# Attention biases and the query reversal: from VectorE operations on the scores to products with the anti-diagonal matrix on TensorE

**Trace summary.** The page is one execution under the profiler, slowest core; times in us unless marked ns, Lnnn a source line. Parts: engine busy times, 40 slices in busy tenths (PEclk is TensorE's granted clock), DMA queues, the critical chain, the costliest instruction groups (busy, mean ns, idle before and its releaser), DMA issues.

```text
span 2692.6 us, 45777 instructions
## 1 busy us (share of the span) xinstructions
PE 2652.2 (98%) x19280; PEld 2391.9 (89%) x19280; DVE 1685.1 (63%) x2923; ACT 469.2 (17%) x918; POOL 51.2 (2%) x72
## 2 busy tenths in 40 slices
PE   6999999999999999999999999999999999999999
PEld 1399999999997877777778999999999999999999
DVE  3687867786785666666655537566566654556643
ACT  0231211121211222222220002111111111122211
POOL 0000000000000000000000000000000000000000
PEclk9999999999999999999999999999999999999999
DMA  9856755575556233333354546555555454455542
GB/s 387 307 167 203 233 178 194 176 245 190 174 169 197 82 114 113 113 113 113 113 203 157 163 151 185 161 169 174 158 180 161 151 162 138 148 158 160 163 141 79
DMA packets 381818, 453.85 MB, mean 169 GB/s; under 512 B 20596, under 2 KB 351848, under 8 KB 380648
## 3 DMA queue, kind: packets, MB, share of 16 engines
q1 hardware_dynamic: 351520, 356.69, 42.7%
q0 software_dynamic: 19520, 75.50, 7.8%
q10 hardware_dynamic: 10632, 19.51, 2.0%
HBM read 443.49 MB, written 8.19 MB: 168 GB/s over the span
## 4 chain that ended last, share of the span: by engine, by line
PE 98%; DMA 1%; DVE 0%; ACT 0%; issue 0%; SPq 0%; DVEq 0%; ACTq 0%
PE bank L583 91%; PE wide L583 5%; DMA w<-in_ada_w 1%; PE wide L586 1%; PE bank L586 0%; DVE xT L1835 0%; DVE yT L1836 0%; DVE ssq L2309 0%; ACT hT L1289 0%; ACT rs L1289 0%; DVE yT L2233 0%; ACT work L1289 0%; DVE work L2233 0%; DVE hT L1862 0%; DVE hT L2446 0%
## 5 line engine op out<-in xcount | busy, mean ns | idle before, releaser
L583 PE MATMUL bank<-hT,w 128*128 128x128 f32 (+2 forms) x6240 | 898.1, 302 | 6.1 <-ACT hT L1289 4.6
L583 PEld LDWEIGHTS bank<-hT,w 128*128 128x128 f32 x6240 | 786.0, 193 | 104.4 <-issue 89.6
L583 PE MATMUL bank<-yT,w 128*128 128x128 f32 (+1 forms) x3776 | 526.3, 299 | 1.0 <-DVE yT L2233 1.0
L583 PEld LDWEIGHTS bank<-yT,w 128*128 128x128 f32 x3776 | 493.2, 192 | 22.8 <-DVE yT L2233 1.2
L1289 ACT ACTIVATE work<-bank 128x512 f32<-128x512 f32 (+3 forms) x294 | 151.5, 522 | 1228.5 <-PE bank L583 1177.1
L583 PE MATMUL bank<-hT,work 128*128 128x128 f32 x2672 | 316.8, 275 | 0.0
L583 PEld LDWEIGHTS bank<-hT,work 128*128 128x128 f32 x2672 | 307.4, 192 | 0.0
L583 PEld LDWEIGHTS bank<-w,hT 128*128 128x128 f32 x1792 | 245.0, 191 | 19.3 <-issue 5.7
L583 PE MATMUL bank<-w,hT 128*128 128x128 f32 (+2 forms) x1792 | 261.3, 305 | 0.0
L1289 ACT ACTIVATE work<-work 128x512 f32<-128x512 f32 (+3 forms) x299 | 168.3, 569 | 275.1 <-DVE work L2083 155.5
L1926 DVE SCALAR_TENSOR_TENSOR work<-xT,silc,work 128x512 f32<-128x512 f32 x240 | 180.2, 751 | 35.1 <-DMA xT<-in_ada_w 28.3
(11 more groups left out here) (222 smaller groups left out, 2409.3 us busy)
## 6 DMA issues: line engine op xcount, KB each, us to landing
w<-in_na_ssd_w_in SPq DMA_DIRECT2D x48, 2048.0 KB, 11.4
xT<-in_ada_w POOLq DMA_DIRECT2D x64, 1024.0 KB, 8.7
w<-in_sc_w_in SPq DMA_DIRECT2D x32, 2048.0 KB, 9.3
w<-in_w_in SPq DMA_DIRECT2D x32, 2048.0 KB, 9.6
w<-in_na_ssd_w_out SPq DMA_DIRECT2D x16, 2048.0 KB, 9.3
w<-in_ada_w SPq DMA_DIRECT2D x12, 2048.0 KB, 11.8
w<-in_na_ssd_w_in SPq DMA_DIRECT2D x16, 1024.0 KB, 8.8
w<-in_sc_w_out SPq DMA_DIRECT2D x8, 2048.0 KB, 8.2
```

The costliest lines, as they stand in the source:

```text
L583: return nc.tensor.matmul(dst, lhsT, rhs, start=start, stop=stop, skip_group_check=free)
```

**Old kernel.**

| | before |
|---|---|
| median of 3 runs | 2694.91 us (2694.76 to 2699.99) |
| the profiled execution: time, span of its records | 2694.76 us, 2692.6 us |
| TensorE matmuls (PE) busy | 2652.2 us, 98% |
| TensorE weight loads (PEld) busy | 2391.9 us, 89% |
| VectorE (DVE) busy | 1685.1 us, 63% |
| ScalarE (ACT) busy | 469.2 us, 17% |
| mean granted TensorE clock | 0.996 of full speed |

**Computes.**

```python
# neighbourhood attention: 4 rows of 64 tokens, so all 256 keys are in reach
bias = rpb[:, dr_idx[None, :, None], dc_idx[:, None, :]].reshape(nh, GRID_W, kh * GRID_W)
s_lat = jnp.einsum('bqhd,bkhd->bhqk', qr, kb).astype(jnp.float32) * scale + bias.astype(jnp.float32)
s_lat = jnp.where(mask, s_lat, -jnp.inf)
s_ctx = jnp.einsum('bqhd,bkhd->bhqk', qr, k_ctx).astype(jnp.float32) * scale
pr = jax.nn.softmax(jnp.concatenate([s_lat, s_ctx], axis=-1), axis=-1).astype(v.dtype)

# chunk-band attention
scores = jnp.einsum('bhcid,bhcpd->bhcip', qc, kband).astype(jnp.float32) * (d ** -0.5)
bias = rel_table.astype(jnp.float32)[:, rel_idx]
scores = scores + bias[None, :, None]
```

**Patch.** The bias is no longer added by VectorE. TensorE adds it in PSUM: behind each score product, which now leaves its accumulation group open, stands a second product with the anti-diagonal matrix ANTI as weights and the bias rows as the moving operand, so the rows come out in natural order. The queries are written in natural order, and the outputs are read in natural order; the helper that made reversed views is gone. The wait for the bias tables moves from VectorE to TensorE, and the DMA queue now waits for the score products of the earlier heads and not for their maxima.

```diff
--- before.py
+++ after.py
@@ -485,7 +485,7 @@
 
             at = a * (2 * 465) if isinstance(a, int) else sp.snap(a * (2 * 465))
 
-            wait(sp, na_max, 4 * a)
+            wait(sp, na_sc, 4 * a)
             for h in range(2):
                 for half in range(2):
                     src = bass.AP(ins["na_rpb"].tensor, at + h * 465 + (5 - (1 - half)) * 31 - 48,
@@ -554,7 +554,7 @@
         def ch_biases(a):
             at = a * (2 * RELN) if isinstance(a, int) else sp.snap(a * (2 * RELN))
             sp.wait_ge(ch_mask, 1)
-            wait(sp, ch_max, 4 * a)
+            wait(sp, ch_sc, 4 * a)
             for h in range(2):
                 for half, n in ((0, T), (1, T - 64)):
                     src = bass.AP(ins["rel_rev"].tensor, at + h * RELN + 1 + half * 64, [[1, 64], [1, n]])
@@ -678,10 +678,12 @@
 
         def na_scores(a, h):
             pe.wait_ge(na_kq, 3 * a + 3)
+            pe.wait_ge(na_hk, a + 1)
             wait(pe, na_p, 4 * a + 2 * h)
-
             for qb in range(2):
-                mm(bank[3 + qb][:, :], qhat[:, h, qb * P:(qb + 1) * P], khat[:, h, :]).then_inc(na_sc, 1)
+                mm(bank[3 + qb][:, :], qhat[:, h, qb * P:(qb + 1) * P], khat[:, h, :], True, False)
+                rows = hankel[:, h, 2 - 2 * qb:6 - 2 * qb, :].rearrange("p a b -> p (a b)")
+                mm(bank[3 + qb][:, 0:T], ANTI, rows, False, True).then_inc(na_sc, 1)
 
         def na_transposes(a, h):
             pe.wait_ge(na_pn, 4 * a + 2 * h + 2)
@@ -1183,10 +1185,14 @@
 
         def ch_scores(a, h):
             pe.wait_ge(ch_kq, 2 * a + 2)
+            pe.wait_ge(ch_hk_in, 64 * a + 64)
             wait(pe, ch_p, 4 * a + 2 * h)
-
-            mm(bank[3][:, 0:P], q2[:, h, 0:P], k2[:, h, 0:P]).then_inc(ch_sc, 1)
-            mm(bank[3][:, P:3 * P], q2[:, h, P:T], k2[:, h, :]).then_inc(ch_sc, 1)
+            o = bank[3]
+            mm(o[:, 0:P], q2[:, h, 0:P], k2[:, h, 0:P], True, False)
+            mm(o[:, 0:P], ANTI, hank2[:, h, P:T], False, True).then_inc(ch_sc, 1)
+            o = bank[3][:, P:3 * P]
+            mm(o, q2[:, h, P:T], k2[:, h, :], True, False)
+            mm(o, ANTI, hank2[:, h, :], False, True).then_inc(ch_sc, 1)
 
         def ch_transposes(a, h):
             pe.wait_ge(ch_pn, 4 * a + 2 * h + 2)
@@ -1874,18 +1880,12 @@
         def na_softmax(a, h, link):
             for qb in range(2):
                 dve.wait_ge(na_sc, 4 * a + 2 * h + qb + 1)
-                rows = hankel[:, h, 2 - 2 * qb:6 - 2 * qb, :].rearrange("p a b -> p (a b)")
-                link(v.tensor_tensor(bank[3 + qb][:, 0:T], bank[3 + qb][:, 0:T], rows, ALU.add))
                 v.tensor_reduce(neg_max[:, qb:qb + 1], bank[3 + qb][:, :], AX.X, ALU.max, negate=True).then_inc(na_max, 1)
             for qb in range(2):
                 dve.wait_ge(na_p, 4 * a + 2 * h + qb + 1)
                 link(v.reciprocal(row_inv[:, qb:qb + 1], row_sum[:, qb:qb + 1]))
                 v.tensor_scalar(prob[:, qb, :], prob[:, qb, :], row_inv[:, qb:qb + 1], None, ALU.mult).then_inc(na_pn, 1)
 
-        def reverse(t, n):
-
-            return bass.AP(t.tensor, t.offset + P - 1, [[t.ap[0][0], P], [P, n], [-1, P]])
-
         def na_turned(a, h):
             dve.wait_ge(na_pt, 2 * a + h + 1)
             wait(dve, na_po, 2 * a + h)
@@ -1895,9 +1895,7 @@
             dve.wait_ge(na_po, 2 * a + h + 1)
             if h == 0:
                 wait(dve, y_saved, 16 * a)
-
-            blocks = lambda t: t.rearrange("p (a b) -> p a b", b=P)
-            v.tensor_tensor(blocks(yout[:, h, :]), reverse(bank[5][:, 0:T], 2), blocks(gsil[:, h, :]), ALU.mult).then_inc(na_y, 1)
+            v.tensor_tensor(yout[:, h, :], bank[5][:, 0:T], gsil[:, h, :], ALU.mult).then_inc(na_y, 1)
 
         def silu(out_, raw, sigmoid):
 
@@ -1908,7 +1906,6 @@
             dve.wait_ge(na_hk_in, 64 * a + 64)
             f = hankel.rearrange("p a b c -> p (a b) c")
             v.tensor_tensor(f, f, na_mask, ALU.add).then_inc(na_hk, 1)
-            dve.wait_ge(na_hk, a + 1)
 
         def late_part(i, c):
 
@@ -2019,9 +2016,7 @@
                 na_softmax(a, 1, link)
             sums_one(n + 3)
             dve.wait_ge(na_rs, 3 * i + 1)
-
-            blocks = lambda t: t.rearrange("p (a b) -> p a b", b=P)
-            v.scalar_tensor_tensor(out=reverse(flat(qhat), 4), in0=blocks(flat(qraw)), scalar=qg, in1=blocks(rsn[:, 0, :]), op0=ALU.mult,
+            v.scalar_tensor_tensor(out=flat(qhat), in0=flat(qraw), scalar=qg, in1=rsn[:, 0, :], op0=ALU.mult,
                                    op1=ALU.mult).then_inc(na_kq, 1)
             na_combine(i, 2, kraw[:, :, 0:T])
             if not first:
@@ -2460,12 +2455,8 @@
             v.tensor_tensor(diag, diag, LT.unsqueeze(1).broadcast_to([P, 2, P]), ALU.mult).then_inc(sb_stay, 1)
 
         def out2(a, h, po, y, base):
-
             dve.wait_ge(po, 2 * a + h + 1)
-            blocks = lambda t: t.rearrange("p (a b) -> p a b", b=P)
-            o = bank[5][:, 0:T]
-            v.tensor_tensor(blocks(chunk(yT, base + 2 * a + h)), blocks(o) if base == 0 else reverse(o, 2),
-                            blocks(g2sil[:, h, :]), ALU.mult).then_inc(y, 1)
+            v.tensor_tensor(chunk(yT, base + 2 * a + h), bank[5][:, 0:T], g2sil[:, h, :], ALU.mult).then_inc(y, 1)
 
         def sbreak(i, link):
             first = is_first(i)
@@ -2505,10 +2496,6 @@
         def ch_softmax(a, h, link):
             spans = ((0, P), (P, 3 * P))
             dve.wait_ge(ch_sc, 4 * a + 2 * h + 2)
-            dve.wait_ge(ch_hk_in, 64 * a + 64)
-            o = bank[3]
-            v.tensor_tensor(o[:, 0:P], o[:, 0:P], hank2[:, h, P:T], ALU.add)
-            link(v.tensor_tensor(o[:, P:3 * P], o[:, P:3 * P], hank2[:, h, :], ALU.add))
             for qb, (lo, hi) in enumerate(spans):
                 v.tensor_reduce(negmax2[:, qb:qb + 1], bank[3][:, lo:hi], AX.X, ALU.max,
                                 negate=True).then_inc(ch_max, 1)
@@ -2558,9 +2545,8 @@
                 out2(a, 1, ch_po, ch_y, 8)
             for n, (dst, src, g) in enumerate(((q2, q2raw, qg2), (k2, k2raw, col("k_g2")))):
                 dve.wait_ge(ch_rs, 2 * i + n + 1)
-                blocks = lambda t: t.rearrange("p (a b) -> p a b", b=P)
-                v.scalar_tensor_tensor(out=blocks(flat(dst)) if n == 1 else reverse(flat(dst), 4), in0=blocks(flat(src)),
-                                       scalar=g, in1=blocks(rs2[:, n, :]), op0=ALU.mult, op1=ALU.mult).then_inc(ch_kq, 1)
+                v.scalar_tensor_tensor(out=flat(dst), in0=flat(src), scalar=g, in1=rs2[:, n, :], op0=ALU.mult,
+                                       op1=ALU.mult).then_inc(ch_kq, 1)
             dve.wait_ge(ch_ge, i + 1)
             wait(dve, ch_y, 2 * i)
             silu(flat(g2sil), flat(g2raw), flat(g2exp)).then_inc(ch_g, 1)
```

**After the run.** The kernel now needs 0.70% more time.

| | before | after |
|---|---|---|
| median | 2696.75 us (2694.76 to 2699.99) | 2715.47 us (2713.58 to 2718.82) |
| span of the profiled execution | 2692.6 us | 2711.8 us |
| PE busy | 2652.2 us | 2670.9 us |
| PEld busy | 2391.9 us | 2409.5 us |
| DVE busy | 1685.1 us | 1667.5 us |

The ratio of the times after / before is 1.0070, with a 95% interval of 1.0058 to 1.0082. The kernel is slower by 18.7 us by the medians and by 19.2 us by the spans.

What follows compares the result with a forecast made beforehand. The prediction took TensorE to bound the kernel where the change acts: 17.7 us plus 1.9 us of added products, together 19.6 us, with lighter VectorE and new waits worth about nothing, gave 2714.5 us, 0.7% slower, range 2709 to 2719 us.

Steps and rivals of the forecast that it cites:

- TensorE bounds the kernel around both attentions: Neighbourhood attention: TensorE matmuls busy 500 of 500 us, VectorE 370; last 300 us, with chunk-band attention: TensorE busy 289 us.
- work taken off VectorE: Both attentions: dropping 32 and 16 bias additions shortens VectorE by under 20 us and the end by about nothing.
- the price of a record: Added products in both attentions: each float32 matmul leaves two records, 0.222 us each at 256 columns, 0.119 us at 128.
- 19.6 us for the 48 products: Both attentions: 40 products of 256 columns add 17.7 us and 8 of 128 columns add 1.9 us on TensorE.
- the bias tables would be ready in time: Neighbourhood attention: mask added at 307.4 us, scores needing it start at 314.8 us, so new waits should cost nothing.
- strongest rival: Added products fall into hidden TensorE gaps and lighter VectorE regains idle time: about 2692 us; unlikely, within 0.2% given 0.04.
- 11 us of idle time near the end: Last stretch, 300 us with the chunk-band attention: TensorE's idle 11 us, which the rival has a lighter VectorE bring back.

**Why the prediction was right.**

**What bounds the kernel.** The prediction said that TensorE bounds the kernel around both attentions, so that work taken off VectorE is worth nothing. That holds. With the bias addition gone from VectorE, the natural order and the new waits in place, but no products with the anti-diagonal matrix, the kernel took 2695.71 us, 0.9998 times the kernel before (0.9988 to 1.0007), while VectorE was 17.3 us less busy. The time that VectorE saved there turned into waiting, for the most part at the recombination of block products, for what comes from TensorE by way of ScalarE: 38.9 us before, 52.2 us in that run. In the changed kernel this wait is 59.0 us, but part of its growth belongs to the longer TensorE, as it is 51.4 us in a kernel that only adds the products.

**The main cause.** The 19 us are the 48 products with the anti-diagonal matrix that the change adds on TensorE. The kernel before with 48 products of the same sizes put in, and VectorE's additions kept, took 2715.16 us; the changed kernel took 2715.47 us. TensorE's busy time rose by 18.7 us, from 2652.2 to 2670.9 us, and the span by 19.2 us. The Trainium skill says in "Perfetto Trace Analysis", section "Identifying the Most-Contended Engine", that TensorE's matmul busy share is not a good measure of how close a kernel is to its limit, and names the share of its peak rate and the busy share of the weight loads instead. The weight loads were busy for 89% of the span and the matmuls for 98%, and the added products came through at their full price: the 11% in which no weights were loaded were no room for them.

**The size.** A float32 product leaves two matmul records in the trace. The prediction took the price of a record from the busy time of a group divided by its count, 0.222 us at 256 columns and 0.119 us at 128, and came to 19.6 us for the 48 products. Both prices are slightly too high. From the start of one record to the start of the next the changed kernel's timeline has 0.43 / 2 = 0.215 us at 256 columns and 3.57 / 32 = 0.112 us at 128, which makes 40 x 2 x 0.215 + 8 x 2 x 0.112 = 19.0 us. Dividing a group's busy time also counts the tail through the array wherever a stretch of such records ends; the two records of one product with the anti-diagonal matrix, for instance, are busy for 0.59 us but move what follows by 0.43. The difference of 0.6 us is too small for the times to decide: the spans differ by 19.2 us, the medians by 18.7, and executions of one kernel by up to 6. By stage, the 32 products of the neighbourhood attention cost 14.0 us, against 14.2 by the prediction's prices and 13.8 by the starts, and the 16 of the chunk-band attention 5.3 us, against 5.4 and 5.2. "FP8 and Floating Point Precision" of the Trainium skill, section "TensorE Precision Notes", says that true float32 takes four passes through the array. The trace agrees: with one column in each cycle of the granted clock (1.00, the 2.4 GHz level), an estimate from the four passes is 4 x 256 / 2.4 GHz = 0.427 us for 256 columns and 0.853 us for 512, and the measured distances are 0.43 and 0.86 us.

**The new waits.** The prediction said that the bias tables would be ready in time. It said so from one pair of heads of the neighbourhood attention. In the changed kernel the window mask was added to that table at 311.8 us and the scores began at 316.4 us. The list of TensorE's waits in the changed kernel has the same nine entries as before, and from 2380 us on, where the chunk-band attention runs, only one of 0.5 us for something else, so no wait for a table shows in either attention.

**The other side.** The prediction named as its strongest rival that the products fall into unseen gaps of TensorE, and that a lighter VectorE brings back 11 us of idle time near the end, for a time of about 2692 us. There were no such gaps: products of the same size, placed ahead of the scores instead of behind them, moved the span by 18.9 us. The 11 us were misread. The stretch from 2400 to 2700 us runs 7.4 us past the last record of the kernel before, so at most 4.0 us could come back, and a lighter VectorE brought back none of them: TensorE is still idle for 3.9 us in the last 300 us of the changed kernel. Nor do the rival's terms give its time, since 2694.9 less 11 is 2684 us. Neither slip touches the forecast, whose sum doesn't use them.

**Which part of a product costs.** This the prediction left open. With each of the 48 products cut to two columns the kernel took 2706.34 us, 10.9 us of span above the kernel without them, so each of their 96 records (two to a product) still cost 0.114 us. A record of 256 columns costs 0.215 us and one of 128 columns 0.112 us: at 128 columns a product is already at this floor. The trace of the kernel before could have said so, in the other products of two columns that it has:

```profile
L583 PE MATMUL bank<-cst,work 128*128 128x2 f32 x160 | 18.4, 246 | 0.0
```

These records add 18.4 / 160 = 0.115 us each. The likely floor is the weight load, as each record has its own, though no run separates it from another least time per record. "TensorE: Matmul & The Clock Gate" of the Trainium skill, section "LDWEIGHTS (loading the stationary operand)", puts a weight load of 128 columns at 128 / 1.2 = 107 ns, which is an estimate for this floor; the measured 0.112 and 0.114 us lie near it.

**What to carry to other kernels.**

When one engine is busy for the whole of a stage, price a move of work by what it adds to that engine alone; what it takes off an engine that waits was worth nothing here, though it was 17 us. A float32 product of which there are few (48 among thousands) costs 0.43 us at 256 columns, as much as VectorE's addition took (0.42 us), but on the engine that sets the end. Making such a product narrower helps only down to 128 columns, where it costs about 0.22 us; with two columns it cost no less. Take the price of a record from the starts of neighbouring records: a small group's busy time divided by its count is too high.

**What was not expected of the hardware.**

Directly behind products of 512 columns, which take 0.43 us for each record and so have time for a weight load, products of two columns still cost 2 x 0.114 = 0.23 us each. The float32 product leaves two matmul records and two weight loads. In the timeline of that run only the first of the two loads runs during the wide product ahead; the second begins with the product's own first matmul, of two columns, and what follows comes 0.11 us later. This fits a floor set by the loads and doesn't prove it.
